# An encoder layer with sixteen experts: the first expert's tokens formed on TensorE by products with its 0/1 slot matrix

### What does this kernel compute?

```python
x = x + merged @ w_out[l]
h2 = rms_norm(x, norm_ffn[l])
x = x + hierarchical_moe(h2, ...)

# in hierarchical_moe:
coarse = h @ w_coarse + b_coarse          # 4 groups, the best is taken
fine = h @ w_fine + b_fine                # 4 experts of a group, the best two are taken
w_top = softmax(top_v) * p_grp
# each expert e, with comb the token's weight for it:
g, u = h @ w_gate[e], h @ w_up[e]         # 1024 -> 256
a = silu(g) * u * comb
out += a @ w_down[e]                      # 256 -> 1024
```

### Which lines change?

Expert 0's tokens are no longer gathered and transposed. Its slot matrix is now float32 (`hot0`), and TensorE forms the transposed tokens by products of the h2 tiles in SBUF with it, summed over the four tiles, in place of the warming products. The h2 rows are laid out in SBUF with the feature order already permuted, so the transposes of the other experts read contiguous columns. The gain multiplication of the last tile moves from VectorE to GpSimd, as does the slot matrix of expert 3. The place of a token becomes one VectorE operation instead of two, the selection fewer. GpSimd gathers experts 1, 2 and 3 in a row, ahead of the last scatters. On ScalarE and VectorE the splits of the first weight units and the routing weights of the later tiles come in another order, and expert 0's second half comes ahead of the transposes for expert 1.

```diff
@@ SyncE
         sp.wait_ge(sem("logits"), NT)
+        sp.wait_ge(sem("xt"), 2)
         sp.wait_ge(sem("xg1"), 16)
         sp.wait_ge(sem("xg2"), 16)
         load_unit(2, 1, 7)
@@ ScalarE
         unit_hi(1, 1, 1, 1)
-        weights_exp(2, 2)
...
         xt_take(0, 0)
+        unit_hi(2, 2, 1, 2)
+        weights_exp(2, 2)
+        unit_hi(3, 3, 1, 0)
         for e in range(3):
             step(e)
@@ VectorE
+        def key_base(n0, nn):
+
+            return dve.scalar_tensor_tensor(v(rt, 1060 + NHOT * n0, [NHOT, nn], [1, NHOT]),
+                                            v(selb, 16 * n0, [16, nn], [1, NHOT]), -NO_SLOT,
+                                            v(rt, 1128, [0, nn], [1, NHOT]), MUL, ADD)
...
+            key = v(rt, 1060 + NHOT * n0, [NHOT, nn], [1, NHOT])
+            ins = dve.scalar_tensor_tensor(key, pv((6, 6, 5, 1)[n0], 0, [16, nn], [1, NHOT]), float(NE), key, MUL, ADD)
+            if n0 < NT - 1:
+                ins = place_rows(n0, nn)
...
-            dve.scalar_tensor_tensor(v(h2, D * n, [1, D]), v(x_sb, D * n, [1, D]), v(stat, 24 + n, [1, 1]),
-                                     v(gffb, 0, [1, D]), MUL, MUL).then_inc(sem("h2"), 1)
+            dve.scalar_tensor_tensor(v(h2, D * n, [P, KD], [1, P]), v(x_sb, D * n, [1, KD], [KD, P]),
+                                     v(stat, 24 + n, [1, 1]), v(gffb, 0, [1, KD], [KD, P]), MUL, MUL).then_inc(
+                                         sem("h2"), 1)
...
-        x2_gain(0)
...
-        one_hot(0, 0, NT - 1)
+        one_hot(0, 0, NT - 1).then_inc(sem("hot"), 1)
...
-        x2_gain(1)
...
         place(NT - 1, 1)
-        for e in range(NHOT - 1):
+        one_hot(0, NT - 1, 1).then_inc(sem("hot"), 1)
+        place_rows(NT - 1, 1)
+        for e in range(1, NHOT - 1):
             one_hot(e, NT - 1, 1).then_inc(sem("hot"), 1)
...
-        for e in range(NHOT - 1):
+        dve.wait_ge(sem("e_hi_done"), 1)
+        first_lo(0)
+        for e in range(1, NHOT):
             slot_list(e)
-        one_hot(NHOT - 1, 0, NT).then_inc(sem("hot"), 1)
+        xt_rest(0, 0, (0,))
+        first_lo(1).then_inc(sem("e_lo_done"), 1)
+        xt_rest(0, 0, (1,))
         weight_args(2, 2)
-        slot_list(NHOT - 1)
+        unit_lo(1, 1, 1)
         rows_of(2, 2)
+        weights(2, 2)
         dve.wait_ge(sem("places"), 4)
         link(dve.tensor_reduce(v(rt, 1094, [1, 1]), pv(6, 64, [1, 16]), AX.X, ALU.max))
         done(dve.tensor_scalar(v(flag, 0, [1, 1]), v(rt, 1094, [1, 1]), float(CAP), None, ALU.is_gt), "flag")
-        dve.wait_ge(sem("e_hi_done"), 1)
-        first_lo(0)
-        first_lo(1).then_inc(sem("e_lo_done"), 1)
-        weights(2, 2)
+        unit_lo(2, 2, 2)
@@ TensorE
-        warm(4, 3)
+        def first_tokens(n, ks):
+
+            for k in ks:
+                ins = pe.matmul(pv(4 + k // 4, P * (k % 4), [1, P]), v(h2, D * n + P * k, [1, P]), v(hot0, P * n, [1, P]),
+                                start=n == 0 and k % 4 == 0, stop=n == NT - 1 and k % 4 == 3)
+            return ins
+
+        pe.wait_ge(sem("hot"), 1)
+        pe.wait_ge(sem("h2"), NT - 1)
+        first_tokens(0, range(5))
         x2_turn(NT - 1, 1)
-        warm(4, 3)
+        first_tokens(0, range(5, KD))
+        first_tokens(1, range(1))
         logits(NT - 1, 1)
-        warm(4, 9)
+        first_tokens(1, range(1, KD))
+        first_tokens(2, range(3))
         places(3)
-        warm(4, 3)
-        for e in range(NHOT - 1):
+        first_tokens(2, range(3, KD))
+        pe.wait_ge(sem("hot"), 2)
+        pe.wait_ge(sem("h2_scaled"), 1)
+        first_tokens(NT - 1, range(4)).then_inc(sem("xt"), 1)
+        for e in range(1, NHOT - 1):
             slot_list(e)
-        warm(0, 3)
+        first_tokens(NT - 1, range(4, KD)).then_inc(sem("xt"), 1)
         slot_list(NHOT - 1)
         counts()
-        warm(0, 15)
...
+            if first:
+                pe.wait_ge(sem("xt_lo"), 2)
+                gate_up(0, 1, 1, 1, odd)
             if not peeled or e < 15:
-                tokens(e + 1, (e0 + 1) % 3, 16 * (2 * i + (e0 + 1) // 3 + 1))
...
-        tokens(0, 0, 16)
         warm(0, 2)
@@ GpSimd
+        def x2_gain(half):
+
+            o = D * (NT - 1) + 64 * half
+            pool.wait_ge(sem("x2" if half else "x2_half"), NT if half else 1)
+            pool.tensor_tensor(v(h2, o, [P, KD], [1, 64]), v(x_sb, D * (NT - 1) + 512 * half, [1, KD], [KD, 64]),
+                               v(gffb, 512 * half, [1, KD], [KD, 64]), MUL).then_inc(sem("h2_g"), 1)
...
         scatter(0)
-        scatter(1)
         pool.wait_ge(sem("h2_scaled"), 1)
-        store_h2(n)
+        store_h2(NT - 1)
+        scatter(1, (0,))
+        pool.wait_ge(sem("hot"), 2)
+        for n in range(NT):
+            ins = pool.tensor_scalar(v(hot, P * (NT * (NHOT - 2) + n), [1, P]), v(slots, P * (NHOT - 1), [1, P]),
+                                     v(rt, 1060 + NHOT * n + NHOT - 1, [1, 1]), None, ALU.is_equal)
+        ins.then_inc(sem("iotas"), 1)
+        pool.wait_ge(sem("iotas"), 2)
+        scatter(1, (1,))
...
-        for e in range(3):
-            pool.wait_ge(sem("idx0"), e + 1)
+        pool.wait_ge(sem("idx0"), NHOT - 1)
+        for e in range(1, NHOT):
             gather(e)
-        store_x2(NT - 1)
         pool.wait_ge(sem("rows"), 2)
         pool.wait_ge(sem("wts"), 2)
         scatter(2)
-        pool.wait_ge(sem("idx0"), NHOT)
-        pool.wait_ge(sem("xt"), 2)
-        gather(3)
         scatter(3)
+        store_x2(NT - 1)
```

More of the change, by code:

```diff
@@ L38 @@
 EPS = 1e-6
+NO_SLOT = 65536.0
 RPB_R, RPB_C = 15, 31
@@ L254, in build @@
     flag = at("flag", 97, 1, I32)
-    hot = at("hot", 134.5, NHOT * NT * P, BF16)
+    hot = at("hot", 183.25, (NHOT - 1) * NT * P, BF16)
+    hot0 = at("hot0", 84.5, NT * P)
     slots = at("slots", 82.5, NHOT * P)
@@ L917, in step @@
                 if peeled and e == 0:
-                    unit_hi(2, 2, 1, 2)
                     act.dma_start(v(gfin, 0, [1, D]), a["final_norm"].partition_broadcast(P)).then_inc(sem("gf_in"), 16)
@@ L933, in step @@
             if not peeled or e < 15:
-                unit_hi(3 * e + 3, (n0 + 1) % EU, load_of(n0 + 1, i), 0)
+                if not peeled or e >= 1:
+                    unit_hi(3 * e + 3, (n0 + 1) % EU, load_of(n0 + 1, i), 0)
                 unit_hi(3 * e + 4, (n0 + 2) % EU, load_of(n0 + 2, i), 1)
@@ L1417, in route @@
             link(dve.tensor_reduce(v(rt, 400 + x, [1, 20 * nn]), v(rt, r, [4, 20 * nn], [1, 4]), AX.X, ADD))
-            for j in range(2):
-                ins = dve.tensor_scalar(v(rt, 480 + 80 * j + x, [1, 20 * nn]), v(rt, 400 + x, [1, 20 * nn]), float(j),
-                                        None, ALU.is_equal)
-            link(ins)
[L1422 to L1425, removed]
@@ L1426, in route, with ranked @@
-            link(ins)
-            done(dve.tensor_tensor(v(selb, 16 * n0, [1, 16 * nn]), v(rt, 640 + 16 * n0, [1, 16 * nn]),
-                                   v(rt, 704 + 16 * n0, [1, 16 * nn]), ADD), "chosen")
+            link(dve.tensor_scalar(v(rt, 480 + x, [20, nn], [1, 4]), v(rt, 400 + x, [20, nn], [1, 4]), 0.0, None,
+                                   ALU.is_equal))
+            tiles = range(n0, n0 + nn)
+            def ranked(out, o, n, value, op):
+                return dve.scalar_tensor_tensor(v(out, o + 16 * n, [1, NG4], [NG4, PER]),
+                                                v(rt, 404 + 20 * n, [4, 4], [1, 4]), value,
+                                                v(rt, 480 + 20 * n, [1, 4], [0, 4]), op, MUL)
@@ new lines, in route, with place_rows @@
+            for n in tiles:
+                ins = ranked(selb, 0, n, 1.5, ALU.is_lt)
+            done(ins, "chosen")
+            if n0 == NT - 1:
+                key_base(n0, 1)
+            for n in tiles:
+                for j in range(2):
+                    ins = ranked(rt, 640 + 64 * j, n, float(j), ALU.is_equal)
+            link(ins)
+        def place_rows(n0, nn):
+            return dve.scalar_tensor_tensor(v(rt, 80 + 16 * n0, [16, nn], [1, 16]),
+                                            pv((6, 6, 5, 1)[n0], 0, [16, nn], [1, 16]),
+                                            float(NE), v(rt, 1040, [0, nn], [1, 16]), MUL, ADD)
@@ L1474, in one_hot @@
         def one_hot(e, n0, nn):
-            return dve.tensor_tensor(v(hot, P * NT * e + P * n0, [P, nn], [1, P]), v(slots, P * e, [0, nn], [1, P]),
+            o = v(hot, P * NT * (e - 1) + P * n0, [P, nn], [1, P]) if e else v(hot0, P * n0, [P, nn], [1, P])
+            return dve.tensor_tensor(o, v(slots, P * e, [0, nn], [1, P]),
                                      v(rt, 1060 + NHOT * n0 + e, [NHOT, nn], [0, P]), ALU.is_equal)
@@ L1483, in first_lo @@
                                      raw32(v(e_hi[0], 2 * FF * half, *o)), SUB)
[L1485 to L1490, removed]
         for n in range(NT - 1):
@@ L1508, in _ @@
         dve.wait_ge(sem("iotas"), 1)
+        link(key_base(0, NT - 1))
```

(51 more changed lines are left out.)

### What does the profiler show before the change?

How to read it: one execution, slowest core, us unless ns; L and a number is a source line. 1 busy time by engine, 2 the same in 40 slices (tenths; PEclk the granted TensorE clock), 3 DMA queues, 4 the chain that set the end, 5 groups by cost and what they waited for, 6 DMA issues and landing times.

```text
span 617.2 us, 9155 instructions
## 1 busy us (share of the span) xinstructions
PE 588.9 (95%) x3210; PEld 470.6 (76%) x3210; DVE 422.4 (68%) x790; ACT 324.5 (53%) x539; POOL 217.1 (35%) x236
## 2 busy tenths in 40 slices
PE   6999999999999999999999999999799999999992
PEld 4888788879777777777777888887477788888871
DVE  4888324893577564455742279338889899999967
ACT  5864332231443434543343326225478899899853
POOL 3609986996001800000000000023634874751210
PEclk8999999999999999999999999999999999999997
DMA  8997524220532232212322335974599999999745
GB/s 302 162 244 187 117 69 138 69 68 28 145 103 73 64 103 68 67 51 63 96 69 68 103 102 144 319 285 160 179 354 409 382 379 384 387 385 384 233 110 178
DMA packets 89378, 111.63 MB, mean 181 GB/s; under 512 B 19629, under 2 KB 66895, under 8 KB 89336
## 3 DMA queue, kind: packets, MB, share of 16 engines
q1 hardware_dynamic: 79088, 93.61, 46.6%
q0 software_dynamic: 7280, 15.25, 9.3%
q10 hardware_dynamic: 2968, 2.22, 1.4%
HBM read 102.08 MB, written 14.75 MB: 189 GB/s over the span
## 4 chain that ended last, share of the span: by engine, by line
PE 83%; DVE 7%; ACT 3%; issue 2%; DMA 2%; SPq 1%; POOL 1%; ACTq 1%; DVEq 0%; POOLq 0%
PE bank L1655 23%; PE bank L1657 22%; PE bank L1656 22%; PE bank L1838 2%; PE bank L1812 2%; PE bank L1825 2%; PE bank L2048 2%; DVE e_lo L1539 2%; PE bank L1773 1%; DMA xf<-acc_scratch 1%; PE bank L1678 1%; ACT e_hi L819 1%; DVE w_lo L1017 1%; PE bank L1958 1%; SPq L549 1%
## 5 line engine op out<-in xcount | busy, mean ns | idle before, releaser
L1017 DVE TENSOR_TENSOR w_lo<-raw,w_hi 128x1024 fp32r<-128x1024 f32 x55 | 74.8, 1360 | 101.0 <-ACT w_hi L568 100.6
L1655 PE MATMUL bank<-h_hi,w_hi 128*128 128x512 f32 x320 | 128.2, 401 | 0.4 <-DVE w_lo L1017 0.4
L1657 PE MATMUL bank<-h_hi,w_lo 128*128 128x512 f32 x320 | 124.9, 390 | 0.0
L1656 PE MATMUL bank<-h_lo,w_hi 128*128 128x512 f32 x320 | 124.6, 389 | 0.0
L1539 DVE TENSOR_TENSOR e_lo<-eraw,e_hi 128x2048 fp32r<-128x2048 f32 x47 | 106.9, 2301 | 5.5 <-ACT e_hi L819 5.3
L819 ACT CAST e_hi<-eraw 128x2048 fp32r<-128x2048 f32 x48 | 92.0, 1918 | 7.4 <-PE bank L1657 7.4
L568 ACT CAST w_hi<-raw 128x1024 fp32r<-128x1024 f32 x55 | 57.5, 1045 | 33.9 <-PE bank L1657 33.7
L1657 PEld LDWEIGHTS bank<-h_hi,w_lo 128*128 128x128 f32 x320 | 60.1, 188 | 13.1
L1655 PEld LDWEIGHTS bank<-h_hi,w_hi 128*128 128x128 f32 x320 | 60.1, 188 | 12.5 <-issue 0.7
L2294 POOL TENSOR_TENSOR wcf<-wcf,prt 128x160 f32<-128x160 f32 x1 | 0.5, 459 | 195.3 <-DMA wcf<-in_moe_w_fine 195.3
L1656 PEld LDWEIGHTS bank<-h_lo,w_hi 128*128 128x128 f32 x320 | 60.2, 188 | 11.4
(11 more groups left out here) (408 smaller groups left out, 1236.2 us busy)
## 6 DMA issues: line engine op xcount, KB each, us to landing
raw<-in_w_in SPq DMA_DIRECT2D x40, 512.0 KB, 3.8
eraw<-in_moe_w_gate SPq DMA_DIRECT2D x32, 512.0 KB, 11.7
eraw<-in_moe_w_up SPq DMA_DIRECT2D x32, 512.0 KB, 15.4
eraw<-in_moe_w_down SPq DMA_DIRECT2D x32, 512.0 KB, 13.4
raw<-in_w_out SPq DMA_DIRECT2D x8, 512.0 KB, 3.8
x_sb<-in_x SPq DMA_DIRECT2D x4, 512.0 KB, 5.3
raw<-in_w_mem_kv SPq DMA_DIRECT2D x4, 512.0 KB, 14.5
raw<-in_w_br_na SPq DMA_DIRECT2D x4, 512.0 KB, 3.4
```

What stands on the lines that cost most here:

```text
L1017: dve.tensor_tensor(v(l_, o, [1, 1024]), v(raw, 1024 * (c % RAW), [1, 1024]), raw32(v(h_, o, [1, 1024])), SUB).then_inc(sem("w_lo_done"), 1)
L1655: pe.matmul(dst, w[0], x[0], start=first, stop=False)
L1656: pe.matmul(dst, w[0], x[1], start=False, stop=False)
L1657: return pe.matmul(dst, w[1], x[0], start=False, stop=last)
```

### How long did it take before?

| what | value |
| --- | --- |
| median of three runs | 620.61 us |
| the profiled execution | 618.87 us, span 617.2 us |
| TensorE busy | 588.9 us (95% of the span) |
| VectorE busy | 422.4 us (68%) |
| ScalarE busy | 324.5 us (53%) |
| GpSimd busy | 217.1 us (35%) |
| stage 428.60 to 444.80: TensorE busy | 12.27 of 16.20 us, warming products included |
| stage 444.80 to 470.00: TensorE, VectorE busy | 23.27 and 23.13 of 25.20 us |

### What did the forecast say?

TensorE bounds the kernel outside routing, where VectorE becomes the limit; expert 0 starts some 5 us sooner, of which 3 us reach expert 2 and are kept: 617.8 us, between 615.6 and 619.8.

### Did it help?

Run time went up by 0.62%.

The change made the kernel slower: 624.5 us, the median of 20 runs (619.97 to 626.2), against 619.77 us before (20 runs, 618.85 to 620.95); the ratio is 1.0062, 95% interval 1.0048 to 1.0077. The prediction was 617.8 us, between 615.6 and 619.8. The execution in the trace took 626.2 us, span 624.5 us, the longest of the twenty, so its losses are the upper end; the span is 7.3 us longer than before.

What follows compares the result with a forecast made beforehand.

Steps and rivals of the forecast that it cites:

- the 3 us gained ahead are kept to the end: From expert 2 on, TensorE is busy 128.60 of 130.00 us, so the 3 us gained by then remain.
- Expert 0 starts near 440, 5 us sooner: After routing, store, gather and transposes leave expert 0's path, so it starts near 440 instead of 444.77, some 5 us sooner.
- A float32 product: Each of expert 0's 32 added products takes two passes, about 0.21 us, 7 us in all; the last eight under 2 us.
- VectorE becomes the limit, expert 2 starts near 459: At the first experts, VectorE readies expert 1's second unit near 452.7, not 455.9; expert 2 starts near 459, not 462.05.
- The forecast's terms, counted from 435: VectorE's work: four weight remainders 9 us, token remainders 2.6, gating 0.9, lists, routing weights and flag 4 to 5 us.
- GpSimd's multiplications hold VectorE up for some tenths: GpSimd's new multiplications may delay VectorE by some tenths of a us.
- The strongest slower way: Rows of experts 1 to 3, gathered behind new GpSimd work, land several us late, stalling expert 1: about 622.5 us.

### Why was the prediction wrong?

It forecast a faster kernel at 617.8 us, between 615.6 and 619.8; a slower one at 624.5 us was measured, by 0.62% after the ratio of 1.0062 (1.0048 to 1.0077).

**The main cause.** The rows of expert 4 arrive too late. Experts 0 to 3 get their tokens by lists that are made on the chip, expert 4 is the first that needs the table: scatters to DRAM, the table read back, then the gather. The change put GpSimd work ahead of the last scatters and made them wait for routing weights that VectorE now computes later. The gather of expert 4 was issued at 473.65 us instead of 465.10, and TensorE waited 6.10 us for it; before, it did not wait. (5.26 of these 8.55 us are the later last scatter; the rest was added on the way from it to the gather.) With the gather of expert 4 alone taken off the table (it then works on other tokens) the changed kernel took 617.67 us, 0.9952 of the kernel before (0.9923 to 0.998). The old kernel with nothing but its last four scatters held back, until the fourth weight remainder was done, rose to 631.4 us, and TensorE waited 10.05 us at the same place. (Held back only to the third remainder it took 622.5 us, but the one execution with a trace did not wait there.) Taking the late rows away removes the loss, and making them late enough in the old kernel makes a like loss.

**The step that failed** is the last of the forecast's sum: that the 3 us gained ahead are kept to the end, because from expert 2 on TensorE was busy 128.60 of 130.00 us. A full TensorE showed only that nothing had been late so far. The rows for expert 4 had been asked for at 465.10 and used at 475.59; the median gather of that trace lands 8.1 us after its issue, so the spare time was an estimated 475.59 - 465.10 - 8.1 = 2.4 us. The change spent it from both ends: TensorE came 0.61 us sooner and the gather 8.55 us later. In the changed kernel TensorE is busy 123.90 us of that same stretch, and the 6.10 us that are missing are the wait. The same shows with the lead in full: with only the GpSimd work put back (the gain multiplications and expert 3's slot matrix on VectorE, the first scatters ahead of the store of h2), TensorE came to expert 4 at 472.28, 3.10 us sooner than before the change, and still waited 5.80 us there; that execution took 622.35 us, the median of the kernel was 621.31 us.

**The price of the wait** is more than its 6.10 us. Behind it the granted clock is at half, the 1.2 GHz level (0.50 from 480 to 485 us): eight transposes took 482.86 - 481.25 = 1.61 us where the kernel before had 0.81, and the twelve products after them 4.58 where it had 2.84. Wait and slow work, less the 0.61 us of lead, make the next down product 8.20 us late; at the end of the experts some 7 us are left, and the span is 7.3 us longer. This is the longest of the twenty executions; the medians differ by 624.5 - 619.77 = 4.73 us, and how long the others waited no trace shows.

**Expert 0 starts near 440, 5 us sooner**: half of it came. It started at 442.31 instead of 444.77. VectorE stood still for 2.22 us for the list of expert 3, because its slot matrix was now built on GpSimd, 2.66 us up to 439.9; expert 0's slot matrix of the last tile came at 436.0, where the forecast counted from 435 on. With the GpSimd work put back, expert 0 started at 440.35, as forecast. A float32 product cost 0.25 us (20 passes in 2.48 us, two to a product), not 0.21, so 8 us in all, mostly under other waits.

**VectorE becomes the limit, expert 2 starts near 459**: missed. The forecast's terms, counted from 435, add up to 451.5 to 452.5 for the remainder of expert 1's second weight unit, and it said 452.7. The remainder was ready near 452.74 + 2.25 = 455.0 (before: 455.9), mainly because VectorE began on this work at 436.4 and stood still for the 2.22 us; its own work up to there was no longer than forecast. But TensorE did not wait for this remainder, since it came to that product only at 455.98. It had waited 1.62 us at 452.09 for the token remainders of expert 1, a term that the forecast did not have: expert 0's second half now runs ahead of expert 1's transposes, so nothing is left for TensorE while ScalarE and VectorE split what was transposed. Expert 2 started at 461.55 instead of 462.05, so 0.5 us arrived where 3 were forecast. With the GpSimd work put back that wait was 1.62 us again, the remainder was ready at 450.25 + 2.25 = 452.5, and expert 2 started at 459.06. So the time forecast here was right for a kernel without the GpSimd work, though TensorE did not wait for that remainder there either.

**GpSimd's multiplications hold VectorE up for some tenths**: mis-sized. They took 2.04 and 2.07 us, one VectorE operation that takes 0.17 us otherwise took 2.03 us beside the first, and one that took 0.15 us before took 0.81 us beside the second: some 2.5 us of VectorE's time in place of tenths.

**The strongest slower way**, late rows for experts 1 to 3: the right kind of wait, at the wrong expert. The first wait for gathered rows is at expert 4. The price given for it, 622.5 us, came without a sum and was too low by 2 us.

**The clock at the start** was not in the forecast. After two idle stretches of 1.22 and 1.58 us, with little work between them, the first eight products of expert 0 took some 0.43 us each in place of 0.23; the granted clock was 0.57 from 442 to 446 us. It did not set the time: with the fifteen warming products put back the stretch from 442 to 446 us had a granted clock of 1.00 instead of 0.57, and the kernel took 625.09 us, its ratio of 1.0078 (1.0061 to 1.0095) overlapping that of the change.

**What stays open.** With both the GpSimd work and the order of the routing weights put back, and the products kept, the kernel took 621.32 us (ratio 1.0013, 0.9988 to 1.0038), with the GpSimd part alone put back 621.31 us. Their executions spread from 616.89 to 623.16 us, and only one of each has a trace, so neither the share of the two parts nor the reason for the spread is settled. In both kernels the gathers of experts 1 to 3 still stood ahead of the last scatters; that order was not put back in any run. Nor is it shown where the faster executions of the kernel with expert 4's gather taken off the table gained their 2 to 3 us.

### What carries over to other kernels?

When a change speeds up one stage, look for the next transfer that the faster engine will ask for, and work out its spare time before the change: when the rows are used, less when they are asked for, less how long such a transfer takes to land. A chain of small transfers that depend on each other (scatter, read back, gather) costs nothing until it is later than its user, and then it costs the wait and, after the waits of 5.7 us and more here, the low clock behind it; work that is moved to the engine that issues this chain is not free because the engine looks idle. An order of work that brings forward the first user should not push back what feeds the fifth.

### What did the runs show of the hardware?

A scatter of 128 entries of 8 bytes is slow to land beside the weight loads: the one issued at 456.16 landed after 7.71 us with the DMA engines busy (share 1.00 from 450 to 460 us), while the fastest of that kernel took 2.2 us. Reading the table back and the gather behind it were as slow, so from the last scatter to the rows in place the changed kernel needed 481.12 - 456.16 = 25.0 us.

A VectorE operation on 5 numbers per partition took 2.03 us while GpSimd multiplied from 422.43 to 424.47, against 0.17 us otherwise. The Trainium skill, page "SBUF — State Buffer", section "Who interferes with whom", says that a VectorE instruction with two inputs in SBUF contends with a GpSimd instruction that reads SBUF, that the shared ports are an exclusive lock, and that the order of issue decides which of the two blocks. The trace agrees: the small operation started behind the multiplication and ended at 424.49, with it. It went the other way round too: GpSimd's copy of one column, issued at 471.62 behind a weight remainder that ran from 471.16 to 473.45, ended at 473.51, after 1.89 us, where the kernel before took 0.62 us.

After the wait of 6.10 us TensorE's granted clock was 0.50 (480 to 485 us), the 1.2 GHz level, and eight transposes took 1.97 us by the timeline. After a wait of 0.91 us at the same place, in the kernel with most of the table's feeding put back, they took 1.09 us, as in the kernel before (1.05).
